# Gating one-hot columns on ScalarE, a token per instruction, instead of in a VectorE batch

### Which function is being tuned?

```python
i1 = jnp.take_along_axis(i_top[:, :, 0, :], ci // PEER_TOPK, axis=-1)
i2 = jnp.take_along_axis(i_top[:, :, 1, :], ci % PEER_TOPK, axis=-1)
e = i1 * N_KEYS + i2
gate = jax.nn.softmax(best, axis=-1)
u = u_exp[e]
v = v_exp[e]
act = jax.nn.gelu(jnp.einsum("thkd,td->thk", u, xb))
return jnp.einsum("thk,thkd->td", (gate * act).astype(xb.dtype), v)
```

### What does the change do?

The multiplication of `hot2` by the gates moves from DVE (one instruction of 128x1024 per batch) to ACT (eight of 128x128 per batch, each with one token's gates as its per-partition scale, in place). The gates move from a PSUM bank to SBUF. DVE keeps the two comparisons, `hot1` first, and both count up `column_ready`. ACT makes a batch one tile ahead of the tile behind which PE uses it, between that tile's weight split and GELU.

```diff
+        gate_row = at(19200, TD)
...
-        gate_row = bank[5][:, P:P + TD]
...
+            def gated_columns(batch):
+
+                act_e.wait_ge(column_ready, 2 * batch + 2)
+                if batch == 0:
+                    act_e.wait_ge(chosen_out, 2 * ND)
+                for t in range(batch * HB, (batch + 1) * HB):
+                    last = a.activation(hot2[:, t % HOT, :], hot2[:, t % HOT, :], ACT.Copy, scale=gate_row[:, t:t + 1])
+                last.then_inc(hot_ready, 1)
+
             for e in range(NE):
                 if e + 3 < NE + 2:
                     split_high(e + 3)
+                if 0 <= e + 1 - FIRST_SPREAD < BATCHES:
+                    gated_columns(e + 1 - FIRST_SPREAD)
                 gelu(e)
...
-                row, column, gate = (x[:, batch * HB:(batch + 1) * HB].unsqueeze(2).to_broadcast(whole_batch)
-                                     for x in (chosenT[:, 0], chosenT[:, 1], gate_row))
+                row, column = (x[:, batch * HB:(batch + 1) * HB].unsqueeze(2).to_broadcast(whole_batch)
+                               for x in (chosenT[:, 0], chosenT[:, 1]))
                 wait(dve, hot_used, HB * (batch - 1))
                 wait(dve, hot_ready, batch - 1)
+                v.tensor_tensor(hot1[:, slot, :], places, row, ALU.is_equal).then_inc(column_ready, 1)
                 v.tensor_tensor(hot2[:, slot, :], places, column, ALU.is_equal).then_inc(column_ready, 1)
-                v.tensor_tensor(hot1[:, slot, :], places, row, ALU.is_equal)
-                dve.wait_ge(column_ready, batch + 1)
-                v.tensor_tensor(hot2[:, slot, :], hot2[:, slot, :], gate, ALU.mult).then_inc(hot_ready, 1)
                 dots_to(TOP_DOTS + (batch + 1) * 3 // 2)
```

### What does the profiler show before the change?

One profiled execution on the slowest core, in us unless ns is written; L12 is line 12 of the kernel. 1 busy time (PEld: TensorE's weight loads), 2 busy tenths in 40 slices (PEclk: granted clock), 3 DMA queues, 4 the chain that ended last, 5 costly groups with the idle time before them and its releaser, 6 DMA issues.

```text
span 2424.7 us, 33067 instructions
## 1 busy us (share of the span) xinstructions
PE 2385.8 (98%) x12359; PEld 2030.6 (84%) x12359; DVE 1551.9 (64%) x2710; ACT 952.8 (39%) x1574; POOL 1282.5 (53%) x735
## 2 busy tenths in 40 slices
PE   9999999999999999999999999999999999999998
PEld 6877866878886877788789999999999888888887
DVE  3347357887404635332479698999962688888876
ACT  3256555222224435523333333444433333333334
POOL 3651424444454432144435887666678666665652
PEclk9999999999999999999999999999999999999999
DMA  6320113565433222032223898999999999999992
GB/s 230 113 88 1 62 61 106 196 210 191 148 105 113 96 78 70 29 103 91 100 87 124 280 327 292 314 358 361 358 356 331 360 405 405 404 398 389 397 374 94
DMA packets 220799, 521.58 MB, mean 215 GB/s; under 512 B 19232, under 2 KB 106336, under 8 KB 220256
## 3 DMA queue, kind: packets, MB, share of 16 engines
q1 hardware_dynamic: 127152, 334.09, 38.7%
q0 software_dynamic: 41472, 151.01, 16.8%
q10 hardware_dynamic: 52016, 34.36, 4.5%
HBM read 469.02 MB, written 50.36 MB: 214 GB/s over the span
## 4 chain that ended last, share of the span: by engine, by line
PE 81%; DVE 8%; DMA 5%; ACT 2%; issue 2%; POOL 2%; SPq 0%; DVEq 0%; ACTq 0%
PE bank L2426 54%; PE bank_and L2426 14%; DMA ring<-weights 3%; PE bank L2583 3%; PE bank_and L3034 2%; PE bank_and L2573 1%; PE bank L3034 1%; POOL weight_split L917 1%; DMA arena<-expert_acts 1%; DVE arena L2130 1%; PE bank_and L2548 1%; PE bank L2548 1%; ACT weight_split L1080 1%; DVE arena L2203 0%; DVE arena L2200 0%
## 5 line engine op out<-in xcount | busy, mean ns | idle before, releaser
L2426 PE MATMUL bank<-h_split,weight_split 128*128 128x512 f32 (+1 forms) x4464 | 908.1, 362 | 13.2 <-POOL weight_split L917 3.2
L2426 PEld LDWEIGHTS bank<-h_split,weight_split 128*128 128x128 f32 x4464 | 780.8, 189 | 117.8 <-POOL weight_split L917 9.4
L917 POOL TENSOR_TENSOR weight_split<-ring,weight_split 128x1024 fp32r<-128x1024 f32 x182 | 452.0, 2484 | 669.4 <-ACT weight_split L1080 669.2
L2426 PE MATMUL bank<-late_weight_split,weighted_split 128*128 128x512 f32 x1512 | 363.7, 389 | 0.0
L1080 ACT ACTIVATE weight_split<-ring 128x1024 fp32r<-128x1024 f32 x182 | 192.3, 1056 | 425.1 <-PE bank L2426 273.0
L2426 PEld LDWEIGHTS bank<-late_weight_split,weighted_split 128*128 128x128 f32 x1512 | 283.6, 188 | 58.8
L948 POOL DMA_INDIRECT arena<-weights,arena x288 | 279.3, 970 | 72.0 <-issue 47.0
L934 POOL TENSOR_TENSOR weight_split<-ring,weight_split 128x1024 fp32r<-128x1024 f32 x86 | 207.2, 2410 | 90.7 <-ACT weight_split L1470 88.2
L934 POOL TENSOR_TENSOR late_weight_split<-ring,late_weight_split 128x1024 fp32r<-128x1024 f32 x63 | 159.9, 2538 | 161.8 <-ACT late_weight_split L1470 161.8
L2130 DVE CUSTOM_DVE_ANT_0 arena<-arena,bank_and 128x1024 f32<-128x1024 f32 x160 | 191.5, 1219 | 71.4 <-DMA arena<-weights,arena 64.9
L2426 PE MATMUL bank_and<-late_weight_split,weighted_split 128*128 128x512 f32 x756 | 192.0, 390 | 1.4 <-DVE weighted_split L2287 1.4
(11 more groups left out here) (429 smaller groups left out, 3223.6 us busy)
## 6 DMA issues: line engine op xcount, KB each, us to landing
ring<-weights SPq DMA_DIRECT2D x493, 512.0 KB
gates_spread<-arena ACTq DMA_DIRECT2D x24, 1024.0 KB
arena<-gates_spread SPq DMA_DIRECT2D x96, 256.0 KB
expert_acts<-arena SPq DMA_DIRECT2D x128, 176.0 KB
arena<-expert_acts SPq DMA_DIRECT2D x128, 176.0 KB
arena<-weights,arena POOLq DMA_INDIRECT x288
arena<-bias_sel ACTq DMA_DIRECT2D x1, 2048.0 KB, 10.3
arena<-bias_band ACTq DMA_DIRECT2D x1, 2048.0 KB, 7.7
```

The source lines that it names most:

```text
L917: nc.gpsimd.tensor_tensor(w_split[:, (count - 1) % 2, 1, :], ring[:, n % RING, :], w_split[:, (count - 1) % 2, 0, :], ALU.subtract).then_i ...
L2426: ins = mm(*args, start=start, stop=stop)
```

### What were the times without the change?

| | |
|---|---|
| median of 3 runs | 2425.27 us (2420.68 to 2431.25) |
| the profiled execution, span | 2424.7 us |
| PE busy | 2385.8 us (98%) |
| DVE busy | 1551.9 us (64%) |
| ACT busy | 952.8 us (39%) |
| POOL busy | 1282.5 us (53%) |
| granted TensorE clock, mean | 0.997 |
| chain that ended last | PE 81%, DVE 8%, DMA 5%, ACT 2% |

### What was predicted before the run?

The prediction took PE to bound the kernel where the change acts, at 5.60 us a round; 2425.3 us plus 1.2 us for the first batch gave 2426.5 us, with a range of 2419 to 2434 us.

### What happened to the run time?

The edit cost 0.99% of the run time.

The changed kernel takes 2448.72 us in the median of 4 runs (2442.88 to 2452.56), against 2423.64 us for the kernel before, run beside it. The ratio is 1.0099, with a 95% interval of 1.0072 to 1.0125: 25 us, or 1.0%, slower. The profiled execution has a span of 2450.8 us.

The account below looks back on a forecast made before the run.

Parts of the forecast that it names:

- ACT comes to 4.7 us of a 5.60 us round, so the work fits: In the spreading loop, ACT's 2.40 us a round plus about 2.3 us for a batch stays within the 5.60 us round.
- Eight instructions are about 2.3 us: On ACT, 128x128 instructions with a per-partition operand last 0.39 us, following every 0.29 us, so a batch is about 2.3 us.
- the first batch costs some 1.2 us more: Only the first batch has no lead: 1.21 us on DVE become about 2.4 us on ACT in front of PE.
- The strongest way to the other side is that the instructions do not overlap: ACT's round becomes 5.9 us, 0.3 too long in 48 rounds, about 2441 us; slower by over 0.5% had chance 0.09.
- DVE's idle time buys nothing: In the loop, DVE loses 1.21 us a round, 58 us over 48 batches, none of which PE waits for.

### Why was the prediction wrong?

**The main cause.** The eight multiplications were put in front of the GELU, and so they delay, by 2.44 us in each round of the loop, the GELU and what waits for it: SP's store of the hidden values (the hidden store) and the weight load that SP issues behind that store. The loop of weight load, weight split, multiplications, GELU and next weight load then takes longer than the two rounds of PE that it serves. Transfers land later besides, and a second loop, through the gate store that has to land before ACT fills its part of the stage buffer again, holds ACT up as well. With the GELU put in front of the multiplications, and nothing else altered, the kernel took 2426.11 us where the kernel before took 2424.94 us; the changed kernel took 2448.72 us, 25 us or 1.0% more than the kernel before beside it. With the multiplications left in front of the GELU and both loops cut, the weight load moved ahead of the hidden store and the stage buffer given a third part, it took 2428.49 us.

**"ACT comes to 4.7 us of a 5.60 us round, so the work fits": the step that failed.** The size was right, the conclusion was not. ACT runs its instructions in the order of the program, and busy time says nothing of what stands behind an instruction. The forecast asked whether ACT had 2.3 us to spare in a round; it had to ask whether the GELU could come 2.44 us later. With the GELU first ACT is busy for 83.49 us of 100 and PE is full, while in the slow kernel ACT is busy for 72.88 us and PE has gaps: the order decided, not the load. The copies to the stage buffer stand behind the multiplications in either order, which by itself cost nothing.

**The loop, in numbers.** With the change, one weight load followed another along the chain of waits at 1571.23, 1583.72, 1596.60 and 1609.32 us, 12.7 us apart in the mean, and each such step is two rounds of the kernel: 8.3 to 8.7 us until the tile lands, 0.92 us to split it, 2.44 us of multiplications, 0.36 us for the GELU and 0.32 us for the store. Two rounds of PE take 11.26 us (with the GELU first, matmuls of successive rounds start at 1526.30 and 1531.93 us). With the GELU first a tile landed 6.3 us after its issue in the median, which makes the same sum without the multiplications an estimated 7.9 us, over 3 us less than PE's two rounds. With the 2.44 us alone it would be 10.3 us, still less. So by this sum the delay and the later landing of the tiles, 7.8 us in the median with the change, closed the loop together; the forecast looked at neither.

**Two loops, not one.** With the weight load moved ahead of the hidden store the changed kernel still took 2445.01 us (ratio 1.0085), and ACT then waited 22.1 us for gate stores. With a third part of the stage buffer alone it took 2459.13 us (ratio 1.0113), and ACT still waited 62.5 us for weight tiles. With both it took 2428.49 us (ratio 0.9994). Either loop alone is enough for a loss of about 1%, which is why cutting one seemed to show that it did not matter.

**"Eight instructions are about 2.3 us" and "the first batch costs some 1.2 us more": right.** The eight took 2.44 us, and PE's wait ahead of the first batch grew from 0.84 to 2.17 us. The Trainium skill, "ScalarE: Activation LUTs", in the section "What ACT_TABLE_LOAD costs", gives an ACTIVATE with one pointer operand 280 ns and 0.833 ns per column, and an overlap of 93 ns between neighbours. By that rule an estimate is 387 ns for 128 columns and 2.44 us for eight instructions; the trace agrees, with 388 ns and 2.44 us.

**"The strongest way to the other side is that the instructions do not overlap", with 2441 us: near in time, wrong in cause.** They do overlap, and ACT was never full. Adding eight copies in front of the GELU to the kernel before, with the multiplication left on DVE, gave 2459.32 us (ratio 1.0148), so a loss of this kind comes without any batch that depends on ACT; that it is not the work of the eight instructions, the run with the GELU first shows.

**"DVE's idle time buys nothing": right.** With the GELU first, the kernel without DVE's 58 us of multiplications has the ratio 0.9997.

**How the waits become 25 us.** By the totals of the two profiled executions, 26.1 us apart, PE is idle for 15.6 us more and busy for 10.5 us more, with the same 12359 matmuls. The idle time goes with the 17.6 us that PE waits for ACT in the stage. The longer busy time goes with the granted clock, which falls to 0.98, 0.95 and 0.98 in the three stretches from 1521 to 1787 us, where it was 1.00 before; if PE's work scales with it, that is an estimated 8 us, from 79, 100 and 87 us of stretch. The clock is not what makes the loss: an execution of the changed kernel with a mean granted clock of 0.997, that of the profiled one before, has a span of 2449.5 us against 2424.7 us.

**Why the tiles landed later: a companion, and not a shown cause.** The share in which the DMA engines are busy does not tell the kernels apart: it is 0.90 to 1.02 in these stretches with the change, and 1.01 to 1.04 with the GELU first. (From 1300 to 1400 us, at a share of 0.72, a tile lands in 4.8 us.) What differs is the place of the weight load among the gathers of rows that POOL issues. With the change, and then with the GELU first:

```profile
1601.38 0.96 POOL L948 DMA_INDIRECT arena<-weights,arena  x1 [0.15 <-issue]
...
1601.81 0.64 SPq L744 DMA_DIRECT2D ring<-weights  x1
```

```profile
1599.56 1.09 SPq L744 DMA_DIRECT2D ring<-weights  x1
...
1601.45 0.96 POOL L948 DMA_INDIRECT arena<-weights,arena  x1 [0.16 <-issue]
```

From 1521 to 1780 us, 41 of 42 weight loads of the changed kernel were issued 0.25 to 0.49 us behind a gather; with the GELU first all 46 were issued 1.9 us ahead of one, as in the kernel before. In the four other kernels with eight instructions in front of the GELU nearly all loads stand about 0.45 us behind a gather, and their tiles land after 7.7 to 8.0 us in the median, those with both loops cut included. No run moved the gathers alone. The Trainium skill, "DMA: Bandwidth & Descriptors", in the section "Issuing engines are not separate DMA queues", says that transfers started by ScalarE, SyncE and GpSimd run on the same 16 engines and interleave, which agrees with a load that lands later when a gather was issued just ahead of it.

**What stays open.** A gate store lands 15.2 us after its issue in the median with the change, and 11.0 us with the GELU first, where ACT waited for none. In the slow kernel hidden store, weight load and gate store are issued within 1 us (1583.36, 1583.72 and 1584.32 us); but so they are in the kernel before (1608.67, 1609.04 and 1609.65 us), where ACT never waited for one. The views of that trace give no landing times, but its records of single packets do: the last packet of a gate store ended 10.7 us after the issue in the median, against 14.5 us with the change and 10.5 us with the GELU first, read the same way. So it is not the three issues close together that lengthen the store; what does was not tried.

### What carries over to other kernels?

Before giving an in-order engine more work, list what waits for each of its later instructions, transfers above all, and follow them round to where that engine waits for them; idle time on the engine is room only if that loop has it too. Do not take the landing times of the kernel before for granted in that sum: a transfer that is issued later meets other transfers. New work that is needed last in a round belongs behind the instruction that releases a transfer. And where cutting one suspected loop brings little, cut the second one as well before dropping the theory: either of two loops can hold up the same engine.

### What did the runs show of the hardware?

The issue of a gate store on ACT took 0.37 us as a rule. In the kernel with the weight load ahead of the hidden store and a third part of the stage buffer, where a gate store lands after 19.8 us in the median, six of the 24 issues took 3.2 to 5.87 us. With only one of these two edits, a single issue was long, 2.41 us with the weight load moved and 2.51 us with the third part. Here is ACT in the kernel with both, where the next split starts only when the issue is done:

```profile
1632.34 3.35 ACTq L1492 DMA_DIRECT2D gates_spread<-arena  x1
1635.79 1.06 ACT L1472 ACTIVATE third_weight_split<-ring 128x1024 fp32r<-128x1024 f32 x1 [3.48 <-issue]
```

So there ACT no longer waited for the landing of a gate store, but in part for the issue of one. The cause of the long issue was not tried.

The same idle time of PE did not always have the same price. After 2.17 us of idle time the first 16 matmuls of the spreading took 3.63 us with the change, and after 2.19 us they took 2.05 us with the GELU first. From 1523.3 to 1527.0 us the granted clock with the change was 0.54, near the lower of its two levels (1.2 and 2.4 GHz); with the GELU first it was 1.00 over the 16 matmuls. PE, with the change:

```profile
1523.37 3.63 PE L3043 MATMUL bank_and<-arena 128*128 128x128 f32 x16 [2.17 <-ACT arena L1513]
```
